# Final norm and output store moved from a closing stage into the expert rounds

**Profile.** The page is one execution under the profiler, slowest core; times in us unless marked ns, Lnnn a source line. Parts: engine busy times, 40 slices in busy tenths (PEclk is TensorE's granted clock), DMA queues, the critical chain, the costliest instruction groups (busy, mean ns, idle before and its releaser), DMA issues.

```text
span 1172.3 us, 17049 instructions
## 1 busy us (share of the span) xinstructions
PE 1075.3 (92%) x6970; PEld 528.1 (45%) x6970; DVE 457.9 (39%) x1060; ACT 253.1 (22%) x480; POOL 114.7 (10%) x215
## 2 busy tenths in 40 slices
PE   7999999999998999999989699999999999999930
PEld 4666665767754664555553233333333333333310
DVE  4799998370067752322443111111111111111127
ACT  4300112112553872321211010001000110001014
POOL 0000000000063000000320111111111111111000
PEclk9999999999997999999989899999999999999975
DMA  8121123004003013001988599998999999999949
GB/s 314 46 90 39 44 72 52 1 11 129 20 2 148 2 43 129 37 36 48 411 352 280 233 412 420 420 420 349 422 419 420 419 419 405 418 419 419 419 170 366
DMA packets 56081, 271.73 MB, mean 232 GB/s; under 512 B 9536, under 2 KB 14464, under 8 KB 31552
## 3 DMA queue, kind: packets, MB, share of 16 engines
q1 hardware_dynamic: 47536, 248.14, 53.7%
q0 software_dynamic: 6720, 17.86, 3.9%
q10 hardware_dynamic: 1744, 4.61, 1.0%
HBM read 251.20 MB, written 23.57 MB: 234 GB/s over the span
## 4 chain that ended last, share of the span: by engine, by line
PE 52%; DMA 21%; DVE 18%; ACT 4%; issue 2%; POOL 1%; SPq 1%; POOLq 0%; ACTq 0%; DVEq 0%
PE psB L1186 10%; PE psA L1158 9%; DMA arena<-hn_rows,ints 9%; DVE psC L1699 7%; DMA arena<-in_w_down 5%; DMA arena<-in_w_up 5%; PE psA L1008 5%; PE psB L1008 4%; PE psA L685 3%; PE psC L809 3%; PE psB L685 3%; PE psA L828 2%; PE psC L1143 2%; DMA arena<-expert_rows 1%; DVE arena L1699 1%
## 5 line engine op out<-in xcount | busy, mean ns | idle before, releaser
L1158 PE MATMUL psA<-arena 128*32 128x512 f32 x2688 | 296.4, 598 | 5.1 <-DMA arena<-in_w_up 3.0
L1158 PEld LDWEIGHTS psA<-arena 128*32 128x32 f32 x2688 | 85.8, 111 | 198.1 <-issue 194.3
L1186 PE MATMUL psB<-arena 128*32 128x512 f32 x1344 | 150.8, 600 | 3.5 <-DMA arena<-in_w_down 2.8
L685 PE MATMUL psA<-arena 128*128 128x360 f32 (+1 forms) x384 | 120.8, 474 | 7.4 <-DVE arena L1573 7.4
L2165 DVE TENSOR_TENSOR arena<-psA,arena 128x512 f32<-128x512 f32 x21 | 14.5, 692 | 274.0 <-issue 240.1
L685 PE MATMUL psB<-arena 128*128 128x360 f32 (+1 forms) x384 | 118.9, 468 | 0.0
L685 PEld LDWEIGHTS psA<-arena 128*128 128x128 f32 x384 | 73.4, 192 | 51.7 <-DMA arena<-in_w_cm 7.4
L685 PEld LDWEIGHTS psB<-arena 128*128 128x128 f32 x384 | 72.8, 190 | 43.5 <-issue 0.5
L1699 DVE SCALAR_TENSOR_TENSOR psC<-arena,params,psC 128x1024 f32<-128x1024 f32 x70 | 90.0, 1286 | 0.0
L1186 PEld LDWEIGHTS psB<-arena 128*32 128x32 f32 x1344 | 43.1, 111 | 95.6 <-issue 92.7
L2170 DVE SCALAR_TENSOR_TENSOR arena<-psB,phase_tables,arena 128x1024 f32<-128x1024 f32 x21 | 27.0, 1284 | 126.4 <-PE psB L1186 126.4
(11 more groups left out here) (433 smaller groups left out, 1165.5 us busy)
## 6 DMA issues: line engine op xcount, KB each, us to landing
arena<-in_w_gate SPq DMA_DIRECT2D x64, 1024.0 KB, 20.0
arena<-in_w_up SPq DMA_DIRECT2D x64, 1024.0 KB, 19.8
arena<-in_w_down SPq DMA_DIRECT2D x64, 1024.0 KB, 28.3
arena<-expert_rows SPq DMA_DIRECT2D x16, 512.0 KB, 10.4
arena<-in_w_cm SPq DMA_DIRECT2D x15, 512.0 KB, 3.6
arena<-in_xT SPq DMA_DIRECT2D x8, 544.0 KB, 8.3
arena<-in_w_out SPq DMA_DIRECT2D x1, 4096.0 KB, 12.3
arena<-in_x_rows SPq DMA_DIRECT2D x8, 512.0 KB, 7.6
```

Of the source, the lines that this page charges most:

```text
L685: mm = te.matmul(AB[j % 2][:, 512 * b:512 * b + hi - lo], wring[:, j % 4, k * P:(k + 1) * P], xn[:, k, lo:hi], start=(k == 0), stop=(k == ...
L1158: mm = te.matmul(psA[tile, m * FF:(m + 1) * FF], xgT[:, k, tile], (wg, wu)[m][o % RG][:, k, :], start=(k == 0), stop=(k == KT - 1))
L1186: mm = te.matmul(psB[tile, n * 512:(n + 1) * 512], hT[:, k * P + c * TW:k * P + c * TW + TW], w, start=(k == 0), stop=(k == 3))
```

**Timings so far.**

| what | value |
|---|---|
| median of 3 runs | 1177.1 us (1173.5 to 1178.69) |
| span of the profiled execution | 1172.3 us |
| PE busy | 1075.3 us (92%) |
| DVE busy | 457.9 us (39%) |
| ACT busy | 253.1 us (22%) |
| POOL busy | 114.7 us (10%) |
| DMA bytes, mean rate | 271.73 MB, 232 GB/s |
| of these by the indirect (software) queue | 17.86 MB |
| gate and up products, L1158 | 296.4 us busy, 2688 matmuls |
| down products, L1186 | 150.8 us busy, 1344 matmuls |

**Reference program.**

```python
h  = x + concat[SSD(u_a), ConvModule(u_b), BandAttn(u_c), S5(u_d)] @ w_out
hn = rmsnorm(h, g_ffn)
# hierarchical mixture of experts: 4 groups of 8 experts, best group, then its best 2 experts
grp  = argmax(hn @ w_group);  p_grp = softmax(hn @ w_group)[grp]
top_l, top_i = top_k((hn @ w_expert)[grp], 2)
gate = softmax(top_l) * p_grp
y    = sum over the 2 experts e of gate_e * (silu(hn @ w_gate[e]) * (hn @ w_up[e])) @ w_down[e]
out  = rmsnorm(h + y, g_final)          # y_p (1024 rows) and y_s (64 rows)
# w_gate, w_up: 32 x 1024 x 512; w_down: 32 x 512 x 1024
```

**Patch.** Each round now adds its result to the rows it gathered. A new buffer in DRAM, `first_sums`, one row for a token, takes the place of `expert_rows`. Of a token's two experts, the one whose round comes first gets `h + gate * expert` and scatters it to `first_sums`. The round of the second gathers that row over the gathered `hn` row (indices out of range leave the others as they are), adds its product, norms the row and scatters it to the output. The scatters are masked in the same way by indices out of range. `first_sums` is filled with `x` early in the kernel. For a token's two rows to lie in different rounds, experts are now ranked by group first and inside the group second, `CAPS` and `VISIT` are new (the slots still sum to 2,688, 21 rounds), and no round has two experts of one group. ScalarE moves the product's transpose before the scaling of the rows. The spill blocks work in the same way as the rounds. The closing stage is gone; `g_final` is loaded before the rounds.

```diff
-CAPS = [160] * 2 + [128] * 5 + [96] * 10 + [64] * 9 + [32] * 6
-VISIT = [26, 16, 8, 29, 24, 18, 14, 21, 9, 7, 31, 1, 3, 13, 23, 17, 10, 22, 6, 12, 2, 20, 0, 28, 27, 15, 25, 19,
-         5, 4, 30, 11]
+CAPS = [192, 160, 128, 128, 64, 64, 64, 32, 128, 128, 96, 96, 96, 64, 64, 64,
+        128, 96, 96, 96, 64, 32, 32, 32, 96, 96, 96, 96, 64, 32, 32, 32]
+VISIT = [19, 7, 3, 14, 20, 16, 6, 15, 8, 27, 5, 26, 2, 11, 30, 9, 23, 25, 18, 10, 1, 31, 4, 13, 28, 0, 17, 29,
+         12, 22, 21, 24]
+assert all(len({VISIT[o] // EPG for o in x}) == len(set(x)) for x in QUADS)
...
             sp.wait_ge(proj, len(TILES))
+            sp.dma_start(sum_dram, a["x_rows"]).then_inc(s_filled, 16)
...
+            sp.wait_ge(rt_dve, RT["slots"])
+            sp.dma_start(gfin, a["g_final"]).then_inc(s_wout, 16)
             for q in range(1, NQ + 1):
...
             sp.wait_ge(spilled, 1)
-            for i in range(NT):
-                for k in range(2):
-                    sp.dma_start(og[i][k][0:NTOK[i], :], out_dram[k * T + i * P:k * T + i * P + NTOK[i], :]
-                                 ).then_inc(s_og[i], 16)
-            for i in range(NT):
-                sp.wait_ge(f_dve_y, i + 1)
-                dst = o["y_p"][tok(i), :] if i < NT - 1 else o["y_s"]
-                sp.dma_start(dst, yrow[i][0:NTOK[i], :]).then_inc(s_yo, 16)
...
 # ScalarE
             def rows_scaled(q):
 
                 ac.wait_ge(s_tab, 16 * (q + 1))
                 if q:
-                    ac.wait_ge(s_os, 16 * q)
-                ac.activation(orow, xg[q % 3], ACT.Identity, scale=scales[q % 2][:, 1:2]).then_inc(m_dnA, 1)
+                    ac.wait_ge(s_rg, 16 * q)
+                else:
+                    ac.wait_ge(m_xt, 1)
+                ac.activation(xg[q % 3], xg[q % 3], ACT.Identity, scale=scales[q % 2][:, 1:2]).then_inc(m_dnA, 1)
+
+            def rows_rms(q):
+
+                ac.wait_ge(m_dnD, q + 1)
+                if q:
+                    ac.wait_ge(s_yo, 32 * q)
+                ac.activation(yrow, xg[q % 3], ACT.Square, accum_out=msq[q % 2]).then_inc(*m_rms.of("sq"))
+                ac.wait_ge(*m_rms.at(q, "sq"))
+                ac.activation(msq[q % 2], msq[q % 2], ACT.Sqrt, scale=1.0 / D, bias=col("eps")
+                              ).then_inc(*m_rms.of("rms"))
 
             for q in range(NQ):
                 activated(q)
+                product_moved(q)
                 if q:
                     rows_scaled(q - 1)
-                product_moved(q)
+                    rows_rms(q - 1)
...
 # VectorE
             def rows_added(q):
                 ve.wait_ge(m_dn, DC * (q + 1))
                 ve.wait_ge(m_dnA, q + 1)
-                ve.scalar_tensor_tensor(out=orow, in0=psB[:, 0:D], scalar=scales[q % 2][:, 0:1], in1=orow,
+                ve.scalar_tensor_tensor(out=xg[q % 3], in0=psB[:, 0:D], scalar=scales[q % 2][:, 0:1], in1=xg[q % 3],
                                         op0=ALU.mult, op1=ALU.add).then_inc(m_dnD, 1)
+
+            def rows_normed(q):
+                ve.wait_ge(*m_rms.at(q, "rms"))
+                ve.reciprocal(minv[q % 2], msq[q % 2]).then_inc(m_inv, 1)
+                ve.wait_ge(m_inv, q + 1)
+                ve.scalar_tensor_tensor(out=yrow, in0=xg[q % 3], scalar=minv[q % 2], in1=gfin, op0=ALU.mult,
+                                        op1=ALU.mult).then_inc(m_y, 1)
...
 # GpSimd
             def gather(q):
 
                 if q in (1, 2):
                     po.wait_ge(m_xt, q)
                 elif q:
-                    po.wait_ge(m_dnD, q - 2)
...
+                    po.wait_ge(s_first, 16 * (q - 2))
+                    po.wait_ge(m_y, q - 2)
+                po.indirect_dma_start(xg[q % 3], None, hn_dram, at_rows(slot_in[:, q:q + 1]), bounds_check=end_rows,
+                                      oob_is_err=False).then_inc(s_xg[q % 3], 16)
...
+            def gather_first_sums(q):
+
+                po.wait_ge(s_first, 16 * q)
+                po.wait_ge(m_xt, q + 1)
+                po.indirect_dma_start(xg[q % 3], None, sum_dram, at_rows(slot_y[:, q:q + 1]), bounds_check=end_rows,
+                                      oob_is_err=False).then_inc(s_rg, 16)
+
+            def scatter_first_sums(q):
 
                 po.wait_ge(m_dnD, q + 1)
...
+                po.indirect_dma_start(sum_dram, at_rows(slot_out[:, q:q + 1]), xg[q % 3], None, bounds_check=end_rows,
+                                      oob_is_err=False).then_inc(s_first, 16)
+
+            def scatter_y(q):
+
+                po.wait_ge(m_y, q + 1)
+                po.indirect_dma_start(o["y_p"], at_rows(slot_y[:, q:q + 1]), yrow, None, bounds_check=end_y,
+                                      oob_is_err=False).then_inc(s_yo, 16)
+                po.indirect_dma_start(o["y_s"], at_rows(slot_s[:, q:q + 1]), yrow, None, bounds_check=end_s,
+                                      oob_is_err=False).then_inc(s_yo, 16)
...
             for q in range(NQ):
-                scatter(q)
+                scatter_first_sums(q)
                 if q + 2 < NQ:
                     gather_scales(q + 2)
+                if q + 1 < NQ:
+                    gather_first_sums(q + 1)
+                scatter_y(q)
                 if q + 3 < NQ:
                     gather(q + 3)
```

The routing on VectorE gets further dependent steps, each waiting for the one before (the count of steps up to the slots goes from 197 to 207, and up to the gate table from 234 to 256): group sums and ranks, which of a token's two rounds is the later one, and the index lists `slot_y` and `slot_s`. A sample of them:

```diff
+                    linkr(ve.tensor_reduce(gsum[0:E], count.rearrange("p (g e) -> p g e", g=G), AX.X, ALU.add))
...
+                    linkr(ve.tensor_tensor(above4[0:E], bc(gkey[0:E], 1, G), bc(gkey[0:E], 2, G), ALU.is_gt))
+                    linkr(ve.tensor_reduce(grank[0:E], above4[0:E], AX.X, ALU.add))
...
+                linkr(ve.tensor_scalar(slott[:, 0:n], slotc[:, 0:n], float(T), AWAY, ALU.is_lt, ALU.mult))
+                linkr(ve.tensor_tensor(slott[:, 0:n], slott[:, 0:n], slotm[:, 0:n], ALU.add))
+                ve.tensor_copy(slot_y[:, at:at + n], slott[:, 0:n])
```

More of the change, by code:

```diff
@@ L70 @@
 BEYOND, MAGIC = 1024.0, 12582912.0
+AWAY = 4096.0
 BLOCKS = OVG * OVJ
@@ L92 @@
 P5 = {"mags": 10, "angles": 18, "tables": 77, "picks": 82, "w": 94, "cc": 100, "g": 106}
[L93 to L97, removed]
+RT = {"rw": 3, "pre0": 26, "pre1": 42, "pre2": 58, "pre3": 74, "pre4": 90, "above": 98, "ranked": 102, "scaled":
+      103, "pre5": 120, "dest4": 129, "pre6": 145, "dest6": 154, "pre7": 170, "pre8": 186, "dest7": 195, "slots": 207,
+      "dm": 208, "d4": 209, "spill": 216, "rows": 246, "table": 256}
 class Steps:
@@ L148, in encoder_step @@
         tables = sb("phase_tables", 2 * ST * P)
-        ints = sb("ints", 1 + BLOCKS + 2 * NB + NQ + 4, I32)
+        ints = sb("ints", 1 + BLOCKS + 2 * NB + NQ + 6, I32)
         def col(name, i=0, n=1):
@@ L248, in encoder_step @@
         xgT = m4.take(D).rearrange("p (k n) -> p k n", k=KT)
-        actg, hmid, hT = (m4.take(FF) for _ in range(3))
-        orow = m4.take(D)
+        hmid, hT = (m4.take(FF) for _ in range(2))
+        gfin = m4.take(D)
         xg = [xg0, m4.take(D), arena2[:, (NT - 1) * D:NT * D]]
[L253 to L261, removed]
+        late_at = m4.at
+        yrow = m4.take(D)
+        more_ints = m4.take(2 * NB).bitcast(I32)
+        slot_y, slot_s = more_ints[:, 0:NB], more_ints[:, NB:2 * NB]
+        assert m4.at <= arena4.shape[1]
         sm = Arena(small)
@@ L299, in encoder_step @@
         scaled = rt.take(2 * E)
+        gsum, gkey, grank = (rt.take(G) for _ in range(3))
+        above4 = rt.take(G * G).rearrange("p (g x) -> p g x", g=G)
+        valf = rt.take(2 * NT).rearrange("p (i k) -> p i k", k=2)
         slotf = rt.take(OVG + 1)
@@ L305, in encoder_step @@
         scales = [rt.take(2) for _ in range(2)]
-        eps4 = rt.take(1)
         pairs = negmask
@@ L320, in encoder_step @@
         assert rb.at <= arena4.shape[1] and rt.at <= tables.shape[1] and ru.at <= USED_UP
-        rs = Arena(arena4, 5632)
-        cmp = arena4[:, 5632:5632 + E * THR]
-        picked = arena4[:, 5632:5632 + 2 * NT * E].rearrange("p (i k e) -> p i k e", k=2, e=E)
+        rs = Arena(small)
+        lt = Arena(arena4, late_at)
+        order2, late2, sval = (lt.take(2 * NT).rearrange("p (i k) -> p i k", k=2) for _ in range(3))
+        later = lt.take(NT * 2).rearrange("p (i k) -> p i k", k=2)
+        gdiff = lt.take(NT)
+        cmp = arena4[:, lt.at:lt.at + E * THR]
+        picked = arena4[:, lt.at:lt.at + 2 * NT * E].rearrange("p (i k e) -> p i k e", k=2, e=E)
         sp_low, sp_blk = ([rs.take(w) for _ in range(2)] for w in (P, BLOCKS))
+        slott = rs.take(BLOCKS)
+        msq = [rs.take(1) for _ in range(2)]
+        minv = [rs.take(1) for _ in range(2)]
+        assert lt.at + 2 * NT * E <= late_at + D and rs.at <= USED_UP
         ia = Arena(ints)
@@ L335, in encoder_step @@
         currow = ia.take(1)
+        cury = ia.take(1)
+        curs = ia.take(1)
         psA = ctx.enter_context(nc.psum_tensor("psA", [P, 1536], F32))
@@ L364, in encoder_step @@
         s_wd = [[sem(f"down{k}_part{c}_in") for c in range(DC)] for k in range(RD)]
-        s_xg = sem("gathered")
```

(128 more changed lines are left out.)

39 lines of the change are left out of this document (16 added, 23 removed).

**Effect.** Change in run time: +17.9%.

The changed kernel took 1386.72 us (median of 4 runs, 1384.19 to 1393.69) against 1177.06 us (4 runs, 1173.5 to 1178.69): 1.179 times the time before, with a 95% interval of 1.175 to 1.184. That is 210 us slower, with a closing stage removed.

What follows compares the result with a forecast made beforehand. TensorE's rounds (22.8 us in a quiet stretch) and DMA bytes at 412 GB/s were taken to share the limit. 1177 - 32 (tail) + 11 (second gather) + 5 (routing, copy) = 1161 us, 8 in 10 between 1,142 and 1,192.

Steps and rivals of the forecast that it cites:

- the new chain: From one round's add to the next: add 1.3, store 8.9, gather up to 10.8, scaling 1.2, handovers 1; 23 us, just fitting 24.
- The removed tail: After the last round's products: 46.1 us replaced by one block's add, norm passes and two stores, 14 us; gain 32 us.
- The extra bytes: Within the rounds: each token's first row gathered again, 4.4 MB at 412 GB/s, 10.7 us; writes stay even.
- The 5 us for routing and the copy of x: Some twenty more dependent VectorE steps in routing and first round, about 4 us; copying x into the sums buffer, 1 us.
- The losing side: The kernel becomes slower instead of faster, at about 1,230 us in its strongest way; chance of slower 0.20.
- another chain: Add to add: store and gather take 14 us each in one queue, chain 31 us; some ten rounds add 70 us.
- Its other way, spill blocks: Spill blocks caused by the new capacities would do the like of the about 1,230 us case; no separate size or chance.

**Why the prediction was wrong.**

**The main cause.** The gather of the rows of round q+3 writes the buffer that round q used. In the changed kernel that buffer comes free only when the store of the first sums out of it has landed, and the gather then stands behind three more indirect issues in GpSimd's stream. The gather is issued 12.6 us after the add of round q instead of 2.9 us, the add comes 2.5 us later, and TensorE wants the rows as soon as the gate and up products of round q+2, 13.9 us long, are done. TensorE waited 228.3 us for these gathers against 19.8 us, and 18 rounds took 670 us instead of 430. With a fourth buffer and otherwise the same transfers of rows (the multiplication by g_final and its load left out, the pass over the row kept) the kernel took 1154.91 us instead of 1386.72 us. That settles it.

**The step that failed.** The prediction asked whether the new chain fits in a round and followed only the one that runs from add to add: store, gather of the first sums, scaling, 23 us in a round of 24. That chain is not what bound; with the gather of sums issued even later, behind the rows' gather, the kernel became 130 us faster, not slower. What it didn't follow is the reuse of the buffer: the diff turned the gather's wait from "the add is done" to "the store has landed", and moved the gather behind a wait and three issues in the same in-order engine. The slack that the old loop had was to be read in the trace of before. There the gather was issued 2.9 us after the add and landed 10.7 us later, 13.7 us in all, and the transposes began 0.04 us after it; and in 11 of 18 rounds TensorE waited 0.3 to 1.3 us for the gather. This loop was already at its limit, so each us added to it had to show in the time.

**The chain in numbers.** One turn of the loop in the changed kernel, near the mean of 37.2 us: transposes 2.0, down products 8.4, turning and moving the product and scaling the rows 2.5, add 1.3, 0.3 to the store's issue, 8.1 until it has landed, 0.2, three issues 3.9, the gather 9.3, together 36.0 us. Four terms are new: 2.5 for the late add; 5.6, since the 8.1 and 0.2 of the store stand where 2.7 for two issues stood; 3.9 for the issues; and 2.3 for the products and transposes at the lower clock (8.4 and 2.0 against 7.0 and 1.1). Without these 14.3 us the turn is 21.7 us, which fits the 22.8 us of a quiet round before. The 18 turns took 28.8 to 41.5 us, and most of that spread is the landing of the gather, 4.3 to 15.3 us; its median of 12.9 us, where it was 10.8 before, is a loss beside the four.

**What each part costs by itself.** The wait for the store alone, put into the kernel before, costs 72 us (1248.34 against 1176.48, one run). Issuing the gather first after that wait gives back 130 us (1256.96, one run), and putting the scaling back ahead of the move of the product gives back 93 us (1294.03). These don't add up to 210, because each acts on the same slack and moves the landings of the transfers too.

On the wait for a store to land the Trainium skill, "DMA: Bandwidth & Descriptors", section "Anatomy of one DMA", gives 2.0 us and the bytes over 436 GB/s for a transfer issued by GpSimd. For a full store of 524 KB that is an estimate of 3.2 us. The traces agree with it only in the best case. In the kernel before with the wait for the store added, 5 of the 21 stores landed in 3.3 to 3.4 us, and the median was 8.4 us. The store of sums, which carries half as many rows, landed in 3.3 us in the median when it was issued right at the end of the products, and in 7.8 us when it was issued 2.5 us later. The measured landing is what such a sum needs.

**What was right.** The removed tail: 46.1 us after the last product became 14.6 us (1367.74 to 1382.38), where 14 were forecast. The extra bytes: in the kernel with four buffers the last weights landed at 1129.2 us, where they landed at 1121.7 us before, 7.4 us later, against 10.7 forecast for the second gather; that kernel doesn't load g_final, so the size is borne out roughly. The 5 us for routing and the copy of x are not to be made out: the transposes of round 2 began at 655.2 us in the changed kernel, at 657.1 before and at 659.4 with four buffers. With the loop broken, the time of 1154.9 us is 6 us from the predicted 1,161. So the sum was right for a kernel that has one more buffer, in part by terms a little too large; the chain that ruled this one was not in it. The losing side was named, but by another chain, given 0.20, and priced at 1,230 us. Its other way, spill blocks, didn't happen: no matmul of a spill block ran.

**What to carry to other kernels.**

When a change works in place in a gathered buffer, follow the buffer and not only the data: list what must finish before the next transfer may write it, where that transfer stands in its engine's order, and when its rows are wanted. Look in the trace of before whether a product already waits for that transfer, as in 11 of 18 rounds here; if it does, the loop has no slack, and what is put ahead of the transfer is paid in those rounds. Here one more buffer was worth 232 us and the urgent transfer issued ahead of the others 130 us, where the stage that was saved was worth 32 us. The fourth buffer took the place of g_final, though; that a complete kernel has room for it is not shown, and the complete variants that were run, 1256.96 and 1294.03 us, stayed slower than the kernel before.

**What the runs showed of the hardware.**

- An engine that waits costs more than its wait. In the changed kernel, in each round TensorE idled about 11 us ahead of the transposes, and they then took 1.97 us instead of 1.16; the down products behind them took 8.4 us instead of 7.0. The granted clock over the rounds was 0.82 of full speed, against 0.99 before, so part of each round ran at the lower of the two levels, 1.2 GHz instead of 2.4. With the wait for the store alone in the kernel before, the same 1.97 and 8.3 us appear.
- Masking rows off by indices out of range doesn't make an indirect transfer cheap to issue. The store to `out_y_s`, whose buffer has 64 rows in all for 21 rounds, took GpSimd the same 1.0 us as the others. Nor does it take packets away: against the kernel before, 62 indirect transfers were added, and the packets of the indirect queue grew from 6,720 to 15,648, which is 144 for each of them on average. The times to landing (changed kernel, 700 to 1,200 us, median) are

```profile
first_sums<-arena,ints POOLq DMA_INDIRECT x14, 7.8
...
out_y_p<-arena POOLq DMA_INDIRECT x13, 8.9
out_y_s<-arena POOLq DMA_INDIRECT x13, 10.2
arena<-hn_rows,ints POOLq DMA_INDIRECT x13, 12.6
```

- The last three of these are issued 1.3 us apart and landed in that order in every round, so a time to landing can hold the waiting for the one ahead. Over the whole kernel `out_y_s` landed 2.5 us after `out_y_p` in the median; what the masked store adds ahead of the gather may be no more than that, and no run leaves it out.
- The same store lands in very different times. In the 16 rounds of the changed kernel from 700 to 1,270 us the store of sums took 6.3 to 9.3 us; issued 2.5 us earlier, it took 3.3 us in the median, but 7.8 to 9.9 us in 4 of 12 rounds. A landing taken from one kernel is not a constant of the transfer, and what decides between the two is open.
